# A decoder layer on eight cores: another first transfer, embedding products moved between two sums, gate chunks finished in turn

## The edit

The first transfer carries only the eight gain columns in place of all 128 vectors and goes out whole on SyncE; the other vectors come later. VectorE scales the first 256 columns of `x` while ScalarE copies the weights. The warm-up has 11 matmuls. Tile `k` = 1 runs high x high and high x low for all positions before low x high. The embedding products move from behind the last output gate to between the two sums of squares, and what they need of VectorE to ahead of the first gate's scaling. The norm's spreading moves between attention parts of the output projection. The gate's chunks run over `k` = 2 to 7 one after the other. Two stores of 512 columns end the kernel.

```diff
-WARM = 8
+WARM = 11
...
-        first = ring[:, LATER_TILES * P:UNIT + NVEC + UNIT // 2]
-        vecs = ring[:, UNIT:UNIT + NVEC]
+        first = ring[:, LATER_TILES * P:UNIT + NGAIN + UNIT // 2]
+        gain = ring[:, UNIT:UNIT + NGAIN]
...
-        STORES = ((0, 320), (320, 640), (640, 1024))
+        STORES = ((0, 512), (512, 1024))
...
-            sp.dma_start(first[0:P // 2, :], first_d[0:P // 2, :]).then_inc(s["first_in"], 16)
+            sp.dma_start(first, first_d).then_inc(s["first_in"], 16)
...
+                    sp.dma_start(vecs[:, :], vecs_d).then_inc(s["vecs_in"], 16)
                     sp.dma_start(masks[:, :], masks_d).then_inc(s["masks_in"], 16)
...
         @block.scalar
-            act.dma_start(first[P // 2:P, :], first_d[P // 2:P, :]).then_inc(s["first_in"], 16)
...
+            first_part("V", 0)
+            first_part("x", 1)
+            first_part("V", 1)
+            scaled_high(1)
+            square(0)
+            square(1)
+            for k in range(2, KT):
+                scaled_high(k)
+                if k % 2 == 0:
+                    split_high(("V", k // 2))
+                square(k)
...
-            act.wait_ge(s["gained"], 2)
+            act.wait_ge(s["gained"], len(CHUNKS))
             act.wait_ge(s["fin_rstd"], 1)
-            c = slice(*STORES[2])
+            c = slice(*STORES[1])
...
         @block.tensor
             for half in range(2):
-                pe.wait_ge(s["u_hi" if half else "first_hi"], 1 if half else 2)
-                for step, (u, w) in enumerate(((uh, wh), (uh, wl), (ul, wh))):
...
+                pe.wait_ge(s["u_hi" if half else "first_u_hi"], 1)
+                pe.wait_ge(s["first_w_hi"], 1)
+                for step, (u, w) in enumerate(((uh, wh), (ul, wh), (uh, wl))):
+                    if step == 1:
+                        pe.wait_ge(s["u_lo" if half else "first_u_lo"], 1)
                     elif step == 2:
-                        pe.wait_ge(s["u_lo"], 1)
+                        pe.wait_ge(s["first_w_lo"], 1)
...
-            for k in range(1, KT):
+
+            pe.wait_ge(s["w_lo"], 1)
+            pe.wait_ge(s["u_hi"], 2)
+            for step, (u, w) in enumerate(((uh, wh), (uh, wl), (ul, wh))):
+                if step == 2:
+                    pe.wait_ge(s["u_lo"], 2)
+                for t in range(NT):
+                    mm = nc.tensor.matmul(B[t][:, :], u[:, 1, P * t:P * t + P], w[:, halves(1)], start=False, stop=False)
+            mm.then_inc(s["split_used"], 1)
+            for k in range(2, KT):
...
-            for j in range(GR):
-                turn_probs(j)
-            sum_squares(0)
-            sum_squares(1)
-
-
             pe.wait_ge(s["halo_normed"], 1)
             for g in range(KVH):
                 nc.tensor.transpose(B[3][:, 400 + 8 * g:408 + 8 * g], probs_halo[:, g, 0:P], ident[0:8, 0:8])
...
+            for j in range(GR):
+                turn_probs(j)
+            sum_squares(0)
+
+            pe.wait_ge(s["probsT_act"], 1)
+            pe.wait_ge(s["probsT_dve"], 1)
+            pe.wait_ge(s["p_lo"], 1)
+            for k in range(PK):
+                n = SPLIT[("E", k)]
+                wh, wl = parts(("E", k))
+                pe.wait_ge(s["w_lo"], n + 1)
+                for half in range(2):
+                    c = halves(half)
+                    nc.tensor.matmul(B[half][:, :], pT_hi[:, k, :], wh[:, c], start=(k == 0), stop=False)
+                    nc.tensor.matmul(B[half][:, :], pT_lo[:, k, :], wh[:, c], start=False, stop=False)
+                    mm = nc.tensor.matmul(B[half][:, :], pT_hi[:, k, :], wl[:, c], start=False, stop=(k == PK - 1))
+                mm.then_inc(s["split_used"], 1)
+
+            sum_squares(1)
...
             output_gate(HH - 1)
...
             pe.wait_ge(s["y_att"], 2)
-            for n in range(4):
...
+            attention_part(0)
+            attention_part(1)
+            spread_o_rstd()
+            attention_part(2)
+            attention_part(3)
...
             for n in range(len(CHUNKS)):
-                gate(n, range(2, KT // 2))
-            for n in range(len(CHUNKS)):
-                gate(n, range(KT // 2, KT))
+                gate(n, range(2, KT))
...
         @block.vector
+            dve.wait_ge(s["first_in"], 16)
+            c = piece("x", 0)
+            nc.vector.tensor_scalar(uh[:, 0, c], slot(("x", 0))[:, c], gain[:, 0:1], None,
+                                    ALU.mult).then_inc(s["first_u_hi"], 1)
+            first_low("x", 0)
+            first_low("V", 0)
+            first_low("x", 1)
+            first_low("V", 1)
...
+            dve.wait_ge(s["p_hi"], 1)
+            nc.vector.tensor_tensor(pT_lo[:, :, :], pT[:, :, :], pT_hi[:, :, :].bitcast(F32),
+                                    ALU.subtract).then_inc(s["p_lo"], 1)
+            for k in range(PK):
+                split_low(("E", k))
             gate_scaled(0)
...
-            gate_scaled(1)
             dve.wait_ge(s["o_rstd"], 1)
...
+            gate_scaled(1)
...
+            gate_applied(0)
+            gate_applied(1)
+            gained(0)
+            gained(1)
+            gate_applied(2)
             dve.wait_ge(s["fin_squared"], 2)
...
-            for a, b in STORES[:2]:
-                nc.vector.tensor_scalar(embed[:, a:b], embed[:, a:b], stats[:, 12:13], None,
-                                        ALU.mult).then_inc(s["fin_dve"], 1)
+            c = slice(*STORES[0])
+            nc.vector.tensor_scalar(embed[:, c], embed[:, c], stats[:, 12:13], None, ALU.mult).then_inc(s["fin_dve"], 1)
```

More of the change, by code:

```diff
@@ L45 @@
 NVEC = 128
+NGAIN = KT
 UNIT = 1024
@@ L109, with trunk_kernel @@
 WHOLE = {u: i for i, u in enumerate(u for u in UNITS if u[0] in "QAGOUW")}
-def trunk_kernel(nc, srcs, first_d, masks_d, level_mask_d, sink_d, sink_halo_d, pT_d, g_final_d, out_d):
+def trunk_kernel(nc, srcs, first_d, vecs_d, masks_d, level_mask_d, sink_d, sink_halo_d, pT_d, g_final_d, out_d):
     ctx = ExitStack()
@@ L130, in trunk_kernel @@
         sink_halo = sb(ctx, "sink_halo", [8, KVH])
-        ring = sb(ctx, "ring", [P, SLOTS * UNIT + NVEC])
+        ring = sb(ctx, "ring", [P, SLOTS * UNIT + NGAIN])
+        vecs = sb(ctx, "vecs", [P, NVEC])
         sp_hi = sb(ctx, "sp_hi", [P, SPLIT_SLOTS, UNIT], F32R)
@@ L280, in trunk_kernel @@
         slot_in = [sem(f"slot_in{n}") for n in range(SLOTS + EXTRA)]
-        names = """first_in first_hi first_lo masks_in sink_in p_in gain_in setup lb_step lb_exp masks_ready
+        names = """first_in first_u_hi first_u_lo first_w_hi first_w_lo vecs_in masks_in sink_in p_in gain_in setup lb_step lb_exp masks_ready
             x_kept squared sq_step u_hi u_lo w_hi w_lo early_down_in gate_w_in gate_w_hi gate_w_lo split_used whole_used
@@ L302, in slot @@
                 return ring_extra[:, PLACE[AT[unit]] - SLOTS, :]
-            at += NVEC if at else 0
+            at += NGAIN if at else 0
             return ring[:, at:at + UNIT]
@@ L311, in arrived @@
             if unit in FIRST:
-                eng.wait_ge(s["first_in"], 32)
+                eng.wait_ge(s["first_in"], 16)
             eng.wait_ge(slot_in[PLACE[AT[unit]]], 16 * TURN[AT[unit]])
@@ L427, in _ @@
                 sp.dma_start(slot(unit), srcs[unit[0]][unit[1]]).then_inc(slot_in[PLACE[i]], 16)
-            for n, (a, b) in enumerate(STORES[:2]):
-                sp.wait_ge(s["fin_dve"], n + 1)
-                sp.dma_start(out_d[:, a:b], embed[:, a:b]).then_inc(s["stored"], 16)
+            c = slice(*STORES[0])
+            sp.wait_ge(s["fin_dve"], 1)
+            sp.dma_start(out_d[:, c], embed[:, c]).then_inc(s["stored"], 16)
             sp.wait_ge(s["stored"], 16 * len(STORES))
@@ L443, in _ @@
             nc.gpsimd.tensor_copy(ident_b[:, :], ident[:, :]).then_inc(s["setup"], 1)
-            pool.wait_ge(s["first_in"], 32)
+            pool.wait_ge(s["first_in"], 16)
             for k in range(KT):
@@ L449, in _ @@
                 nc.gpsimd.tensor_copy(x_own[:, k, :], raw[:, 0:OH])
-                nc.gpsimd.tensor_scalar(u_own[:, k, :], raw[:, 0:OH], vec(G_MIX, k), None,
+                nc.gpsimd.tensor_scalar(u_own[:, k, :], raw[:, 0:OH], gain[:, k:k + 1], None,
                                         ALU.mult).then_inc(s["x_kept"], 1)
@@ L523, in _, with first_part, scaled_high, square @@
             nc.scalar.activation(stats[:, 15:16], zero[:, :], ACT.Identity, scale=ones[:, 0:1])
[L524 to L543, removed]
+            def first_part(kind, half):
+                c = piece(kind, half)
+                if half == 0:
+                    act.wait_ge(s["first_in"], 16)
+                else:
+                    arrived(act, (kind, 0))
+                if kind == "V":
+                    nc.scalar.activation(sp_hi[:, 0, c], slot(("V", 0))[:, c],
+                                         ACT.Copy).then_inc(s["w_hi" if half else "first_w_hi"], 1)
+                else:
```

(78 more changed lines are left out.)

## What the kernel has to compute

```python
def reference(x, p, g_mix, w_in, ...):            # x (1, 1024, 1024), p (1, 1, 1024, 256)
    u = rmsnorm(h, g_mix[i])
    proj = u @ w_in[i]                            # q, f, v, gate of the recurrence; q, k, v of attention
    hq, hf, hi, hg, aq, ak, av = jnp.split(proj, cuts, axis=-1)
    y_hg = hgrn2_mixer(hq, hf, hi, hg, lb_all[i], hg_norm_g[i])   # 4 heads, rmsnorm of o, times sigmoid(hg)
    y_at = swa_sink_attention(aq, ak, av, attn_sinks[i])          # window 128, 8 query heads, 2 key heads
    h = h + jnp.concatenate([y_hg, y_at], axis=-1) @ w_out[i]
    h = h + conv_ffn(rmsnorm(h, g_ffn[i]), w_up[i], conv_w[i], conv_b[i], w_down[i])
    gate = jax.nn.sigmoid(rmsnorm(h, g_ple[i]) @ w_ple_gate[i])   # 1024 x 1024
    h = h + gate * (p[i] @ w_ple_up[i])                           # embedding product, 256 x 1024
    return rmsnorm(h, g_final)
```

## Baseline

| | |
|---|---|
| time, median of 2 runs | 314.83 us (314.07 to 315.58) |
| the profiled execution: its own time / span of its slowest core | 314.35 us / 312.6 us |
| spans of the 8 cores | 309.5 to 312.6 us |
| mean granted clock, cores 0, 1, 6, 7 / cores 2, 3, 4, 5 | 0.982 to 0.986 / 0.991 to 0.993 |
| busy: TensorE / VectorE / ScalarE / GpSimd | 301.1 / 182.2 / 118.9 / 66.7 us |
| chain of waits, share by engine | TensorE 92%, DMA 3%, ScalarE 1%, VectorE 1% |
| mean granted clock, 7.2 to 15 us / 148 to 167 us | 0.78 / 0.91 |
| the two halves of the first transfer, 224 KB each, issue to landing | 4.0 us (SyncE), 5.4 us (ScalarE) |
| last matmul starts / span ends | 305.18 / 312.6 us |

### Its profile

One profiled execution on the slowest core, in us unless ns is written; L12 is line 12 of the kernel. 1 busy time (PEld: TensorE's weight loads), 2 busy tenths in 40 slices (PEclk: granted clock), 3 DMA queues, 4 the chain that ended last, 5 costly groups with the idle time before them and its releaser, 6 DMA issues.

```text
span 312.6 us, 5152 instructions; the slowest of 8 cores (309.5 to 312.6 us)
## 1 busy us (share of the span) xinstructions
PE 301.1 (96%) x2027; PEld 269.9 (86%) x2027; DVE 182.2 (58%) x363; ACT 118.9 (38%) x218; POOL 66.7 (21%) x70
## 2 busy tenths in 40 slices
PE   5999999999999999999999999999999999999990
PEld 5688888988888899988989999999999999999790
DVE  1494894652572638566532119985877668774334
ACT  3775433304031232506541444544334342531143
POOL 1399960300550505221020220000000000000001
PEclk9799999999999999999979999999999999999997
DMA  6999865103000018569399999999999999800001
GB/s 125 289 341 330 289 213 197 68 17 121 0 1 2 0 27 263 185 188 345 115 293 299 259 353 340 331 293 318 342 322 339 337 311 330 282 2 0 2 0 67
DMA packets 17767, 62.00 MB, mean 198 GB/s; under 512 B 2128, under 2 KB 2768, under 8 KB 17744
## 3 DMA queue, kind: packets, MB, share of 16 engines
q1 hardware_dynamic: 17088, 60.14, 59.8%
q10 hardware_dynamic: 656, 1.54, 2.0%
HBM read 61.15 MB, written 0.52 MB: 197 GB/s over the span
## 4 chain that ended last, share of the span: by engine, by line
PE 92%; DMA 3%; ACT 1%; DVE 1%; SPq 0%; issue 0%; POOLq 0%; DVEq 0%; POOL 0%; ACTq 0%
PE B L832 20%; PE B L1076 13%; PE B L768 5%; PE B L769 5%; PE B L770 5%; PE B L1044 5%; PE B L743 4%; PE B L744 4%; PE B L745 4%; PE B L1109 3%; PE B L1108 3%; PE B L1110 3%; DMA ring<-w_x_in 3%; PE B L917 2%; PE B L805 2%; PE B L797 1%
## 5 line engine op out<-in xcount | busy, mean ns | idle before, releaser
L832 PE MATMUL B<-u,ring 128*128 128x128 f32 x272 | 33.2, 275 | 0.0
L832 PEld LDWEIGHTS B<-u,ring 128*128 128x128 f32 x272 | 31.8, 192 | 0.1
L1076 PEld LDWEIGHTS B<-u,ring 128*128 128x128 f32 x256 | 30.8, 190 | 1.2
L1076 PE MATMUL B<-u,ring 128*128 128x130 f32 x256 | 31.1, 274 | 0.0
L768 PE MATMUL B<-uh,sp_hi 128*128 128x512 f32 (+1 forms) x80 | 30.3, 379 | 0.0
L770 PE MATMUL B<-uh,sp_lo 128*128 128x512 f32 (+1 forms) x80 | 29.8, 372 | 0.0
L769 PE MATMUL B<-ul,sp_hi 128*128 128x512 f32 (+1 forms) x80 | 29.8, 372 | 0.0
L519 ACT ACTIVATE sp_hi<-ring 128x1024 fp32r<-128x1024 f32 x20 | 20.8, 1051 | 20.4 <-DMA ring<-w_D_in 9.8
L502 POOL TENSOR_TENSOR stats<-stats 128x1 f32<-128x1 f32 x2 | 0.4, 194 | 122.3 <-ACT gated L686 114.8
L1189 DVE TENSOR_TENSOR sp_lo<-ring,sp_hi 128x1024 fp32r<-128x1024 f32 x20 | 26.5, 1340 | 0.0
L832 PE MATMUL B<-u_own,ring 128*128 128x130 f32 x192 | 24.6, 284 | 0.0
(11 more groups left out here) (277 smaller groups left out, 631.3 us busy)
## 6 DMA issues: line engine op xcount, KB each, us to landing
ring<-w_W_in SPq DMA_DIRECT2D x17, 512.0 KB, 9.7
ring<-w_U_in SPq DMA_DIRECT2D x16, 512.0 KB, 9.1
ring<-w_D_in SPq DMA_DIRECT2D x14, 512.0 KB, 8.1
ring<-w_O_in SPq DMA_DIRECT2D x8, 512.0 KB, 5.0
gt_raw<-w_T_in SPq DMA_DIRECT2D x8, 512.0 KB, 9.3
ring<-w_x_in SPq DMA_DIRECT2D x7, 512.0 KB, 12.6
ring_extra<-w_U_in SPq DMA_DIRECT2D x6, 512.0 KB, 8.0
ring_extra<-w_W_in SPq DMA_DIRECT2D x5, 512.0 KB, 9.3
```

Source lines behind the costliest of these rows:

```text
L832: mm = nc.tensor.matmul(dst, w[:, P * k:P * k + P], rhs(k), start=(k == 0), stop=(k == KT - 1))
L1076: mm = nc.tensor.matmul(B[A_BANK[i % 3]][:, 0:OH], slot(unit)[:, P * k:P * k + P], u2[:, k, :], start=(k == 0), stop=(k == KT - 1))
```

## On the chip

The kernel now needs 1.3% less time.

| | before | after |
|---|---|---|
| time, median | 315.17 us (314.0 to 315.78, 10 runs) | 310.44 us (310.03 to 314.39, 11 runs) |
| ratio, 95% interval | | 0.9869 [0.9838, 0.9900] |
| the profiled execution: its own time / span of its slowest core | 314.35 / 312.6 us (core 7) | 310.36 / 308.6 us (core 3) |
| spans of the 8 cores | 309.5 to 312.6 us | 307.4 to 308.6 us |
| mean granted clock of the 8 cores | 0.982 to 0.993 | 0.992 to 0.997 |

What follows compares the result with a forecast made beforehand. TensorE, busy 96% of the span, was taken to set the time; only its waits, lower-clock time and the tail could be won. 1.2 + 1.7 + 0.3 = 3.2 us, so 314.8 becomes 311.6 us, range 309.8 to 313.6.

Steps and rivals of the forecast that it cites:

- The middle: Around the attention products: dense embedding products remove the 0.47 us wait and probably the clock's fall; 0.5 to 2.2, mean 1.7 us.
- The start: Second tile's first product needs only the high part, longer warm-up raises the clock earlier; 13.5 instead of 14.96 us, 1.2 remain.
- new limit: At the start: low half of the second value weight, ready 1.1 us ahead of use, now limits, leaving 1.2 us.
- The end: Behind the last matmul: sigmoid not queued behind a square, two stores for three, against ScalarE scaling 512 columns; net 0.3 us.
- The way that was named in which the kernel might get slower: Clock falls ahead of the embedding products: 12 matmuls at 0.47 us instead of 0.23, 2.8 us more, 316 us.

Runs made afterwards that it cites:

- start part alone: Kernel before plus smaller first transfer on one queue, VectorE scaling it, warm-up of 11, second tile's high parts first: 313.1 us, ratio 0.9938.
- middle part alone: Kernel before plus embedding products between sums of squares, their splits earlier, halo's transposes first, norm's spreading between attention parts: 313.15 us, ratio 0.9931.

## Afterwards

### Why the prediction was right, and where its steps were wrong

The forecast was 311.6 us, 3.2 us less, of which 1.2 at the start, 1.7 in the middle and 0.3 at the end. Measured were 310.4 us, 4.7 us less, against 315.2 us in the longer series of the kernel before. The main cause of the gain is TensorE's clock, which no longer falls in two short stretches: before the change 60% of the cores had a mean granted clock below 0.990 over the kernel, after it 1%. The middle stretch, from the recurrence's output to the MLP, takes 31.1 us on every core instead of 31.5, 33.1 or 34.6, and since the kernel's time is that of its slowest core, it had nearly always paid for a fall. The start part alone and the middle part alone brought 2.0 us each (313.1 and 313.15 us against 315.12).

**The middle, forecast 1.7 us: the size was right, half of the mechanism was not.** The forecast said that dense embedding products would remove the wait of 0.47 us ahead of the attention products and probably the fall of the clock. They do not remove the wait: with the four small transposes of the halo (the two earlier positions that each core computes as well) put back behind them, TensorE waited 0.47 us on all eight cores again, and the stretch took 31.5 us. They can hold the clock, for in that kernel no core fell. But they were not needed for it. With those four transposes moved ahead of the others, so that ScalarE's copy is in time, and nothing else changed, the kernel took 312.95 us against 315.12, and with the whole middle part 313.15. What brings the clock down before the change is a gap of 0.47 us in the midst of some 7 us of thin work (transposes, one-column products, attention products that fill half of the array); neither was enough without the other. In the three profiled kernels that have it so, the clock fell on 14 of 24 cores, between the gap itself and 1.7 us behind it. Without the gap, or with 2.8 us of full-width products ahead of it, it fell on none of the 40 cores of the other five profiles; with the gap's removal as the only change, on none of eight. One fall costs 1.6 us. On the slowest core before, 16 matmuls of an output gate took 3.01 us instead of 2.06, and the rest lies in the attention products just ahead of them.

The Trainium skill, TensorE: Matmul & The Clock Gate, section "What's actually happening", has the clock gated to 1.2 GHz or passed at 2.4 GHz by how busy TensorE has been of late, by a watch that doesn't start afresh with the kernel. The traces of the cores compared here agree: full-width matmuls of 512 columns follow one another at 0.233 or at 0.43 us, the granted clock is 1.00 or 0.50, and the same instruction stream falls on one core and not on its neighbour.

**The start, forecast 1.2 us, measured 1.8 on the slowest cores of the profiles: mis-sized, for two wrong reasons.** The forecast let the second tile's products start once its high part was ready, since they had waited for the low part, and saw the low half of the next weight as the new limit. In fact only the slowest of the eight profiled cores waited so, for 0.26 us. In the kernel after, the low part is done ahead of the second tile's first product on all eight cores (12.32 against 13.26 us on the slowest), so there the new order of these products brought nothing; on three of 24 other cores with the new start the low part came 0.4 to 0.9 us behind that product, and there the new order spared the wait. The next weight's low half set no limit either, since VectorE came to it earlier too: it was done 1.1 us ahead of its use (17.73 against 18.86). What held the start was the lower clock in the first tile's 18 remaining matmuls. Before, on core 7, behind ScalarE's scaling at 7.99 us:

```profile
8.26 0.97 PE L733 MATMUL B<-sp_hi,ul 128*128 128x512 f32 x2
9.03 2.88 PE L733 MATMUL B<-sp_hi,uh 128*128 128x512 f32 x6
```

After, the six matmuls of the last row take 1.67 us. Above what the 18 need at full speed and the scaling ahead of them, the old start lost 1.4 us on the average of three profiles, nearly all of it by the clock, and at least 0.6 us on 20 of 24 cores; the new one 0.1 us, on none of 24 as much as 0.6. Besides, the rest of the first tile comes 0.5 us earlier on the average. The clock was named in the forecast, but as a help and not as the term. The longer warm-up was a small part of it: alone it gave a ratio of 0.9985 [0.9944, 1.0025], and with 8 instead of 11 matmuls in the kernel after, four cores of one profile took 307.4 to 308.7 us, where the kernel after has 307.4 to 308.6.

**The end, forecast 0.3 us, measured 0.26: the sum was right by luck, its parts were not.** From the last gate product to the end it took 7.38 us before and 7.12 after. The last sigmoid stands 0.09 us nearer to it. The two larger stores gave nothing: from the scaling to the end it takes 3.81 us, before 3.68. The gain of 0.33 us is GpSimd's root of one column, which the forecast had not counted. Before, on core 7:

```profile
299.63 0.55 POOL L505 TENSOR_TENSOR stats<-stats,neg_half 128x1 f32<-128x1 f32 x1
...
306.99 1.39 DVE L1586 TENSOR_TENSOR embed<-h,g_final 128x256 f32<-128x256 f32 x3
...
307.91 0.88 POOL L505 TENSOR_TENSOR stats<-stats,neg_half 128x1 f32<-128x1 f32 x1
```

The same instruction takes 0.55 us while VectorE is idle and 0.88 us while VectorE multiplies two SBUF tensors, and all eight cores show 0.87 or 0.88 before and 0.55 or 0.56 after; so do all cores of the other profiles, by whether they have the old end or the new. With the products done in another order (two of the three chunks ahead of the last sum), VectorE is done ahead of the root. No run tested this by itself. The Trainium skill, SBUF — State Buffer, section "SBUF: two separate sides", has VectorE instructions with two SBUF inputs and GpSimd instructions that read SBUF exclude each other on a shared port pair. These rows agree in that the root took 0.33 us longer beside such products; they don't show where in it the time was lost.

**The sum.** The terms of the two profiles, 1.8 + 1.9 + 0.3 = 4.0 us, against 3.2. The other 0.7 us of the 4.7 lie in the kernel before: its profiled execution took 314.35 us, its median was 315.17, and over 17 executions the median span of its slowest core is 313.3 us and not 312.6. A forecast from one profile had one draw of a loss that strikes cores by chance. The way that was named in which the kernel might get slower, a fall of the clock ahead of the embedding products, did not come in any profile. It was also priced too high: it took 0.47 us for such a matmul at the lower clock, where 0.43 was measured, and one fall cost 1.6 us wherever it came, not 2.8.

Not settled: why in the same work the clock of a core falls for a loss of 1.6 us, of 3.1 us or not at all; whether the embedding products' move brings anything beyond what the halo's transposes bring (the two kernels differ by 0.2 us, less than their ranges); and how the gain at the start divides between the smaller transfer and the scaling on VectorE.

### What to carry to other kernels

Where a kernel of many cores has its mean clock below 1.0 on some cores and not on others, cut the trace at the same instruction on all cores: stretches that differ by a fixed amount show where the clock falls, and what the slowest core pays. There look for a short wait of TensorE in the midst of thin work (transposes, one-column products, half-filled arrays), and move the producer of what it waits for, or put products of full width into the stretch; one of the two was enough here. At a kernel's start the first real products should stand close behind the warm-up: here a smaller first transfer with its scaling on a second engine did more than a longer warm-up.

### What the runs showed of the hardware

- A gap of 0.47 us in some 7 us of thin work brought TensorE's clock to its lower level on 14 of 24 cores, for a loss of 1.6 us or, on five of them, 3.1 us.
- The record of the granted clock says nothing of the time ahead of its first change. In the kernel with the middle part alone it shows 1.00 from 7 to 12 us on all cores, while the rows of core 6 have the two levels side by side:

```profile
9.09 1.05 PE L733 MATMUL B<-sp_hi,ul 128*128 128x512 f32 x2
9.95 2.76 PE L733 MATMUL B<-sp_hi,uh 128*128 128x512 f32 x6
...
14.31 1.56 PE L733 MATMUL B<-sp_hi,ul 128*128 128x512 f32 x6
```

  Six matmuls in 2.76 us there and six in 1.56 us later are the lower and the full clock. So the expectation that the clock's number would tell these kernels apart failed, and the durations had to. The 0.66 of four cores before the change is that of cores whose clock rose and fell again.
- Beside VectorE's multiplications of two SBUF tensors, GpSimd's root of 128 numbers took 0.88 us instead of 0.55, on the chain that ended last. That the one causes the other is read from the rows and not tested apart.
